# All blocks of a unit's weights as three rounded products, and chunk splits ahead of the last unit's copies

## The chip, the cores and the metric

The kernel runs on one core of a Trainium2 chip. The metric is the device time of one execution in microseconds (us). TensorE (PE in the rows) multiplies matrices; VectorE (DVE), ScalarE (ACT) and GpSimd (POOL) work on the tiles around them; SyncE (SP) issues the loads.

## The reference

One program computes two transformer blocks on 256 rows of 1024 elements. The first block, cut to what matters here:

```
h = rms_norm(x, mix_norm_g) @ w_in                      # 1024 -> 3072
mixed = concat(moba_attention(...), diff_attention(...)) # 8 + 4 heads
x = x + mixed @ w_out
x = x + memory_cross_attention(x, mem, ..., w_cq, w_ck, w_cv, w_co)
x = x + (silu(g @ w_gate) * (g @ w_up)) @ w_down         # g = rms_norm(x, ffn_norm_g), 1024 -> 2816 -> 1024
x = rms_norm(x, final_norm_g)
```

The second block takes x and a context of 256 rows:

```
p_lat = h_lat @ w_in ; p_ctx = h_ctx @ w_in              # norms with modulation from c @ w_ada
o = gla_chunk_scan(...)                                  # gated recurrence, forward and backward
y = sigmoid(ga) * (a @ w_a) + sigmoid(gb) * (bm @ w_b)
x = x + gate * rms_norm(y @ w_o)
x = x + gate * rms_norm(moe_ffn(...))                    # 64 experts, 8 for a row
```

All tensors are float32.

## The kernel before

**Units.** The large products of both blocks are cut into units: 1024 rows of a weight matrix (8 blocks of 128) by 512 columns, 2 MB. There are 6 units of w_in, 4 of w_ck and w_cv (the keys and values of the memory), 2 each of w_out, w_cq and w_co, 11 of gate_up (256 columns of each), 6 of down (groups of 8, 8 and 6 blocks, two halves each), 3 of the context and 11 of the latent rows with the second block's w_in: 47 in all. w_branch and w_out_2, the router and the experts are outside of this. The weights lie in two slots that are used in turn. SyncE loads a unit's weights into a slot when the last product of the unit before it in that slot is done (`sync_unit`, L590 to L597), so a load runs beside the products of one unit.

**Two kinds of products.** A unit writes two PSUM banks, one for each 128 rows of the left operand. Its first two blocks (`WHOLE = 2`) go through as full float32 matmuls (`tensor_unit_whole`, L772), which need nothing but the transposed left operand and the landed weights. The other six go in three chunks of two blocks (`STEP = 2`). For them each operand is split into a rounded high part and a low part, the rest, and three products are taken (L791 high by high, L792 high by low weights, L793 low by high weights), 12 matmuls in a chunk. ScalarE makes the high part of the weights of a chunk (`scalar_chunk`, L1511), VectorE the low part as a difference (`vector_chunk`, L1976). The left operand is split once for all units that use it, six blocks of it: ScalarE L1495 (`scalar_left`), VectorE L1960 (`vector_left`). The hidden rows of the down units are split in three groups (ScalarE L1455).

**Places.** High parts of weights stand in one buffer of six blocks. Chunk c of a unit has a place of its own there, which comes free when the last unit's chunk c is done on TensorE.

**Order.** Each engine runs its instructions in the order in which they are written out by hand: `tensor_program` for TensorE, and a function of the same structure each for ScalarE and VectorE. A unit's splits stand after the last unit's copies out of PSUM or adds to x. Work of other kinds stands on TensorE between a unit's whole part and its first chunk (`middle` in `tensor_unit`): small products for w_ada, the turn of the hidden rows, the turn of the context rows.

**A norm.** ScalarE squares the rows and sums them (L1483), the reciprocal root follows, VectorE scales the rows (`vector_scaled`, L1926), TensorE turns them with the identity (`tensor_turn`, L747), and VectorE (`vector_gained`, L1938) or ScalarE (L1536) reads the turned blocks out into the next left operand.

**Cross attention.** After the softmax of the memory scores on ScalarE (L1593), VectorE takes the reciprocal of the sums (L2100) and copies the turned probabilities (L2104); TensorE multiplies them by the values (L939); the result is turned and becomes the left operand of w_co.

## Time and profile before

| | us |
|---|---|
| median of 3 runs | 1474.03 (1472.63 to 1474.9) |
| the profiled execution, its own time | 1472.86 |
| its span in the trace | 1471.1 |
| PE busy | 1354.0 |
| DVE busy | 480.8 |
| ACT busy | 425.3 |
| mean granted TensorE clock | 0.971 of full speed |

The span is what the trace covers; the execution's own time has 1.76 us more around it. The last product of a split unit ends at 743; the expert stage begins at 936 and fills the rest of the span, and neither it nor what stands between is changed. In the rows further down, a line of a timeline gives start, duration, engine, source line, operation and tiles, a count where neighbours are put together, and in brackets the idle time before it with what ended it. Rows of the page's fifth part give busy time and mean ns of one instruction of a group, then the idle time before it.

### The profile page before, as it was taken

To read this page: it belongs to the slowest core of one execution; us is meant where nothing else is said; L and a number is where in the kernel's file an instruction comes from. 1 tells how busy PE (TensorE), PEld (TensorE's weight loads), DVE (VectorE), ACT (ScalarE), POOL (GpSimd) and SP (SyncE) were. 2 spreads that over 40 slices of the span, in tenths; PEclk is the share of its full clock that TensorE was granted. 3 is DMA by queue.
4 is the path that set the end of the run, shared out by engine and by line. 5 is a ranking of instruction groups with operands and counts; after the bars stand their busy time and mean duration, and the time that the engine had idled before them with its cause. 6 is when DMAs were issued, how large, how long until landed. Compare 5 with 4: busy or idle time off the path is not lost. (4 is left out here: it accounts for less than half of the span.)

```text
span 1471.1 us, 19040 instructions
## 1 busy us (share of the span) xinstructions
PE 1354.0 (92%) x7557; PEld 816.0 (55%) x7558; DVE 480.8 (33%) x806; ACT 425.3 (29%) x733; POOL 30.0 (2%) x60
## 2 busy tenths in 40 slices
PE   6999988899999999899998868999999999999995
PEld 3576666766566676567776435544444444444442
DVE  3314534363323335533555215111221112122212
ACT  4334432343423334443452121011111111111111
POOL 1000000010000001000000010000000000000000
PEclk9999999999999999999999988799999999999998
DMA  8862323346886446355410391289999999999990
GB/s 298 281 218 110 114 87 114 114 172 225 277 284 204 177 158 213 129 186 192 169 76 1 115 381 50 115 346 382 399 392 390 375 383 394 392 396 392 391 389 30
DMA packets 112394, 349.81 MB, mean 238 GB/s; under 512 B 5293, under 2 KB 32419, under 8 KB 104016
## 3 DMA queue, kind: packets, MB, share of 16 engines
q1 hardware_dynamic: 109928, 343.91, 61.6%
q10 hardware_dynamic: 2408, 5.11, 0.9%
q8 instruction: 38, 0.62, 0.2%
q14 instruction: 20, 0.16, 0.0%
HBM read 347.93 MB, written 1.07 MB: 237 GB/s over the span
## 5 line engine op out<-in xcount | busy, mean ns | idle before, releaser
L772 PE MATMUL bank<-weights,act_t 128*128 128x512 f32 x336 | 157.1, 615 | 18.2 <-DVE act_t L1938 9.3
L772 PEld LDWEIGHTS bank<-weights,act_t 128*128 128x128 f32 x336 | 65.3, 198 | 89.3 <-issue 87.6
L1265 PE MATMUL bank<-weights,mem_t 128*32 128x512 f32 (+1 forms) x992 | 113.2, 594 | 0.0
L1265 PE MATMUL bank<-work,mem_t 128*32 128x512 f32 (+1 forms) x992 | 113.2, 594 | 0.0
L2477 DVE TENSOR_TENSOR result_low<-bank,result 128x512 fp32r<-128x512 f32 x64 | 44.3, 692 | 131.9 <-ACT result L1812 131.9
L2471 DVE SCALAR_TENSOR_TENSOR work<-work,small,bank 128x256 f32<-128x256 f32 x32 | 15.4, 481 | 213.0 <-ACT work L1789 213.0
L1976 DVE TENSOR_TENSOR weights_low<-weights,ffn_split_weights_high 128x1024 fp32r<-128x1024 f32 x58 | 68.1, 1220 | 39.9 <-ACT ffn_split_weights_high L1511 39.9
L1511 ACT ACTIVATE ffn_split_weights_high<-weights 128x1024 fp32r<-128x1024 f32 x58 | 58.0, 1049 | 52.7 <-DMA weights<-in_w_down 29.1
L1812 ACT ACTIVATE result<-bank 128x512 fp32r<-128x512 f32 x64 | 38.2, 597 | 109.3 <-PE bank L1280 109.3
L1265 PEld LDWEIGHTS bank<-weights,mem_t 128*32 128x32 f32 (+1 forms) x992 | 31.9, 111 | 67.1 <-issue 66.8
L1265 PEld LDWEIGHTS bank<-work,mem_t 128*32 128x32 f32 (+1 forms) x992 | 31.8, 111 | 67.2 <-issue 66.9
L1247 PE MATMUL bank<-pick_both,token_rows 128*128 128x256 f32 x240 | 60.9, 294 | 7.3 <-DVE pick_both L2450 7.3
L1280 PE MATMUL bank<-work 128*32 128x512 f32 (+1 forms) x496 | 59.3, 600 | 7.1 <-ACT work L1801 7.1
L1789 ACT ACTIVATE work<-bank 128x256 f32<-128x256 f32 x32 | 12.3, 384 | 183.6 <-PE bank L1265 183.6
L1976 DVE TENSOR_TENSOR weights_low<-weights,lat_split_weights_high 128x1024 fp32r<-128x1024 f32 x33 | 38.4, 1219 | 70.6 <-ACT lat_split_weights_high L1511 70.6
L1248 PE MATMUL bank<-pick_both,rows_low 128*128 128x256 f32 x240 | 58.5, 282 | 0.8 <-issue 0.8
L1280 PE MATMUL bank<-side_slot,work 128*32 128x512 f32 (+1 forms) x496 | 58.3, 595 | 0.5 <-ACT work L1801 0.5
L1290 PE MATMUL bank<-result,token_of 128*128 128x512 f32 x128 | 53.8, 420 | 1.4 <-DVE result_low L2477 1.4
L791 PE MATMUL bank<-lat_split_weights_high,lat_split_left_high 128*128 128x512 f32 x132 | 54.5, 413 | 0.1
L791 PE MATMUL bank<-ffn_split_weights_high,ffn_split_left_high 128*128 128x512 f32 x132 | 52.8, 400 | 0.7 <-DVE weights_low L1976 0.7
L1247 PEld LDWEIGHTS bank<-pick_both,token_rows 128*128 128x128 f32 x240 | 45.5, 190 | 12.1 <-issue 11.4
L793 PE MATMUL bank<-ffn_split_weights_high,act_low 128*128 128x512 f32 x132 | 51.5, 390 | 0.0
(392 smaller groups left out, 2339.9 us busy)
## 6 DMA issues: line engine op xcount, KB each, us to landing
work<-in_w_expert_gu SPq DMA_DIRECT2D x32, 2048.0 KB, 11.9
weights<-in_w_expert_gu SPq DMA_DIRECT2D x32, 2048.0 KB, 10.8
weights<-in_w_in SPq DMA_DIRECT2D x20, 2048.0 KB, 8.2
work<-in_w_expert_down SPq DMA_DIRECT2D x32, 1024.0 KB, 9.9
side_slot<-in_w_expert_down SPq DMA_DIRECT2D x32, 1024.0 KB, 7.3
side_slot<-in_w_ada SPq DMA_DIRECT2D x12, 2048.0 KB, 8.7
weights<-in_w_gate SPq DMA_DIRECT2D x11, 1024.0 KB, 5.5
weights<-in_w_up SPq DMA_DIRECT2D x11, 1024.0 KB, 8.1
```

What stands on the lines that cost most here:

```text
L772: mm = pe.e.matmul(k.bank[b][:, :], u.left[:, u.r0 + r, t * P:(t + 1) * P], k.slots[u.slot][:, r, :], start=u.start and r == 0, stop=u.sto ...
L791: pe.e.matmul(k.bank[b][:, :], lh, wh, start=False, stop=False)
L793: mm = pe.e.matmul(k.bank[b][:, :], ll, wh, start=False, stop=final and r == u.kd - 1)
L1247: e.matmul(o, k.token_rows[:, t, cs], flat(k.pick_both, t), start=(t == 0), stop=False)
L1248: mm = e.matmul(o, k.rows_low[:, t, cs], flat(k.pick_both, t), start=False, stop=(t == NT - 1))
L1265: mm = e.matmul(k.bank[b][lo:hi, :], k.gathered[s][:, x, lo:hi], k.gu[s][:, own * k.KD + x, :], start=(x == 0), stop=(x == k.KD - 1))
L1280: mm = e.matmul(k.bank[banks[half]][lo:hi, :], k.exp_hidden_t[o][:, x * P + lo:x * P + hi], k.down[s][:, 2 * own + x, half * UNIT:(half + ...
L1290: e.matmul(b[:, :], k.token_of[o][:, t, :], k.result[o][:, cs], start=False, stop=False, skip_group_check=True)
L1511: act.e.activation(u.split.weights_high[:, c - WHOLE:c - WHOLE + STEP, :], k.slots[u.slot][:, c:c + STEP, :], ACT.Copy).then_inc(act.up(S[ ...
L1812: e.activation(k.result[s][:, half * UNIT:(half + 1) * UNIT], k.bank[n.banks[half]][:, :], ACT.Copy).then_inc(S["moe_high"].sem, 1)
L1976: dve.e.tensor_tensor(low, k.slots[u.slot][:, c:c + STEP, :], high, ALU.subtract).then_inc(dve.up(S["weights_low"]), 1)
L2477: return e.tensor_tensor(k.result_low[o][:, cs], k.bank[b][:, :], k.result[o][:, cs].bitcast(F32), ALU.subtract)
```

## The change

The whole part of a unit goes away: all eight blocks, four chunks, are taken as three rounded products. `tensor_unit_whole` stays for w_out_2 alone. So 47 more chunks are split on ScalarE and VectorE, and the left operand is split in all eight blocks (128 x 2048 elements instead of 128 x 1536).

The buffer of high parts keeps its six blocks, but these are now three places (`RING = 3`) that chunks take in turn by their number: a chunk's rounding waits until the chunk three numbers earlier is done on TensorE.

On ScalarE and VectorE a unit's first two chunks (three at a few places) are split before the last unit's copies or adds, the others after them. On TensorE the `middle` work now follows a unit's first chunk. Some buffers have new offsets.

The core of the diff:

```diff
-WHOLE, STEP = 2, 2
+STEP, RING = 2, 3
...
-            u.whole = kd if split is None else WHOLE
-            for c in range(u.whole, kd, STEP):
+            for c in range(0, 0 if split is None else kd, STEP):
                 chunks += 1
-                u.chunks[c] = chunks, by_chunk.get(c)
-                by_chunk[c] = u
+                place = chunks % RING
+                u.chunks[c] = Chunk(chunks, place * STEP, by_place.get(place))
+                by_place[place] = u.chunks[c]
...
-def tensor_unit(k, pe, name, whole_ready, split_ready, middle=None):
-
-    tensor_unit_whole(k, pe, name, whole_ready)
-    if middle is not None:
-        middle()
+def tensor_unit(k, pe, name, left_ready, middle=None):
+
     for c in k.units[name].chunks:
-        tensor_unit_chunk(k, pe, name, c, split_ready)
...
+        tensor_chunk(k, pe, name, c, left_ready)
+        if c == 0 and middle is not None:
+            middle()
...
-    act.e.activation(split.left_high[:, :, :], left[:, WHOLE:k.KD, :], ACT.Copy).then_inc(act.up(k.S["left_high"]), 1)
+    act.e.activation(split.left_high[:, :, :], left[:, :, :], ACT.Copy).then_inc(act.up(k.S["left_high"]), 1)
...
+def scalar_unit(k, act, name, lo=0, hi=None):
+
     u, S = k.units[name], k.S
...
+    for c in list(u.chunks)[lo:hi]:
+        chunk = u.chunks[c]
+        act.wait_ge(S[f"weights{u.slot}_landed"], u.landed)
+        if chunk.before is not None:
+            act.wait_ge(*chunk.before.done)
...
@@ scalar_program
+        if j < 5:
+            scalar_unit(k, act, ("w_in", j + 1), 0, 2)
         for t in range(NT):
             u = k.uses[("w_in", j), t]
...
     scalar_norm(k, act, "cross", k.x_res, 4)
+    scalar_unit(k, act, ("w_cq", 0), 2, 3)
     scalar_left(k, act, "query", k.act_t, k.query_split, 0, k.uses["cross_turn", 3].emptied)
...
     scalar_left(k, act, "cross", k.act_t, k.cross_split, 0, k.uses["oc_turn", 3].emptied)
+    scalar_unit(k, act, ("w_co", 0), 3)
     act.wait_ge(S["ctx_landed"], 16)
     scalar_norm(k, act, "ctx", k.ctx_rows, 8)
...
@@ down
+        if r0:
+            scalar_unit(k, act, ("down", r0 - KD, 1))
+            scalar_unit(k, act, ("down", r0, 0), 0, 2)
         act.own()
         act.e.activation(k.down_split.left_high[:, ks, :], k.hidden_t[:, ks, :], ACT.Copy).then_inc(act.up(S["left_high"]), 1)
...
@@ scalar_ctx
-    scalar_unit(k, act, ("ctx", 1))
+    scalar_unit(k, act, ("ctx", 1), 0, 2)
     act.wait_ge(*k.uses[("down", 16, 1), 1].emptied)
     scalar_norm(k, act, "final", k.x_res, 8)
+    scalar_unit(k, act, ("ctx", 1), 2)
     act.wait_ge(S["x_final"], NT)
     scalar_norm(k, act, "lat", k.x_res, 10)
-    scalar_unit(k, act, ("ctx", 2))
+    scalar_unit(k, act, ("ctx", 2), 0, 2)
...
```

VectorE's program is changed in the same places. Three stretches show how the rows now stand. First VectorE from the product with w_out to the left operand of w_cq (`mix_split_weights_high` are the high parts for w_out, `cross_split_weights_high` those for w_cq and w_co). Before:

```order
L1960 TENSOR_TENSOR act_low<-act_t,mix_split_left_high 128x1536
L2014 TENSOR_TENSOR x_res<-x_res,bank 128x512 x2
L1976 TENSOR_TENSOR weights_low<-weights,mix_split_weights_high 128x1024 x3
L2014 TENSOR_TENSOR x_res<-x_res,bank 128x512 x2
L1926 TENSOR_SCALAR normed<-x_res,small 128x1024 x2
L1938 TENSOR_TENSOR act_t<-bank,cols 128x4x128 x4
L1960 TENSOR_TENSOR act_low<-act_t,query_split_left_high 128x1536
L1976 TENSOR_TENSOR weights_low<-weights,cross_split_weights_high 128x1024 x6
```

Now:

```order
L2041 TENSOR_TENSOR x_res<-x_res,bank 128x512 x2
L2003 TENSOR_TENSOR weights_low<-weights,mix_split_weights_high 128x1024 x2
L2003 TENSOR_TENSOR weights_low<-weights,cross_split_weights_high 128x1024 x2
L2041 TENSOR_TENSOR x_res<-x_res,bank 128x512 x2
L2003 TENSOR_TENSOR weights_low<-weights,cross_split_weights_high 128x1024
L1956 TENSOR_SCALAR normed<-x_res,small 128x1024 x2
L1968 TENSOR_TENSOR act_t<-bank,cols 128x4x128 x4
L1990 TENSOR_TENSOR act_low<-act_t,query_split_left_high 128x2048
```

Two differences of w_cq 0 have moved ahead of the last add to x (L2014, now L2041), and a third ahead of the norm's scaling (L1926, now L1956).

Then VectorE in the cross attention, from the last maximum of the scores to the left operand of w_co. Before:

```order
L2098 TENSOR_SCALAR small<-small 128x2
L2100 RECIPROCAL small<-small 128x8
L2104 COPY work<-bank 128x512 x4
L2111 TENSOR_TENSOR normed<-bank,small 128x512 x4
L1960 TENSOR_TENSOR act_low<-act_t,cross_split_left_high 128x1536
```

Now:

```order
L2127 TENSOR_SCALAR small<-small 128x2
L2003 TENSOR_TENSOR weights_low<-weights,cross_split_weights_high 128x1024 x3
L2130 RECIPROCAL small<-small 128x8
L2134 COPY work<-bank 128x512 x4
L2141 TENSOR_TENSOR normed<-bank,small 128x512 x4
L1990 TENSOR_TENSOR act_low<-act_t,cross_split_left_high 128x2048
```

Three differences of w_co 0 now stand between the maxima and the reciprocal with its copies.

Last ScalarE, from the exponentials of that softmax (L1593, now L1604) to the squares of the context's norm (`junk,small<-work`). Before:

```order
L1593 ACTIVATE work,small<-bank,small 128x256 x8
L1536 ACTIVATE act_t<-bank 128x4x128 x4
L1495 ACTIVATE cross_split_left_high<-act_t 128x1536
L1483 ACTIVATE junk,small<-work 128x1024 x2
L1511 ACTIVATE cross_split_weights_high<-weights 128x1024 x6
```

Now:

```order
L1604 ACTIVATE work,small<-bank,small 128x256 x8
L1520 ACTIVATE cross_split_weights_high<-weights 128x1024 x3
L1545 ACTIVATE act_t<-bank 128x4x128 x4
L1508 ACTIVATE cross_split_left_high<-act_t 128x2048
L1520 ACTIVATE cross_split_weights_high<-weights 128x1024
L1496 ACTIVATE junk,small<-work 128x1024 x2
L1520 ACTIVATE cross_split_weights_high<-weights 128x1024 x4
```

Four roundings of w_co 0 have moved ahead of the squares, three of them ahead of the copies of the turned blocks.

## Rows read from the trace of the kernel before

**Rows 1.** The page's first part: busy time, share of the span and instructions of each engine

```profile
PE 1354.0 (92%) x7557; PEld 816.0 (55%) x7558; DVE 480.8 (33%) x806; ACT 425.3 (29%) x733; POOL 30.0 (2%) x60
```

**Rows 2.** Timeline of TensorE in the down units: two whole parts in succession

```profile
526.80 3.59 PE L772 MATMUL bank<-weights,work 128*128 128x512 f32 x8
...
538.41 3.17 PE L772 MATMUL bank<-weights,work 128*128 128x512 f32 x7
```

**Rows 3.** Timeline of TensorE in a gate_up unit: the step of three rounded products

```profile
422.46 0.39 PE L791 MATMUL bank<-ffn_split_weights_high,ffn_split_left_high 128*128 128x512 f32 x1
...
423.14 0.39 PE L791 MATMUL bank<-ffn_split_weights_high,ffn_split_left_high 128*128 128x512 f32 x1
```

**Rows 4.** The page's fifth part: one chunk's rounding and difference

```profile
L1976 DVE TENSOR_TENSOR weights_low<-weights,ffn_split_weights_high 128x1024 fp32r<-128x1024 f32 x58 | 68.1, 1220 | 39.9 <-ACT ffn_split_weights_high L1511 39.9
...
L1511 ACT ACTIVATE ffn_split_weights_high<-weights 128x1024 fp32r<-128x1024 f32 x58 | 58.0, 1049 | 52.7 <-DMA weights<-in_w_down 29.1
```

**Rows 5.** Timelines of ScalarE, VectorE and TensorE at the start of w_in 0

```profile
17.30 1.48 ACT L1495 ACTIVATE in_split_left_high<-act_t 128x1536 fp32r<-128x1536 f32 x1 [3.53 <-DVE act_t L1938]
...
18.82 1.76 DVE L1960 TENSOR_TENSOR act_low<-act_t,in_split_left_high 128x1536 fp32r<-128x1536 f32 x1 [1.55 <-ACT in_split_left_high L1495]
...
17.41 5.11 PE L772 MATMUL bank<-weights,act_t 128*128 128x512 f32 x7 [0.87 <-DVE act_t L1938]
```

**Rows 6.** Timeline of TensorE at the start of w_co 0

```profile
295.17 3.67 PE L772 MATMUL bank<-weights,act_t 128*128 128x512 f32 x8 [0.83 <-ACT act_t L1536]
```

**Rows 7.** Timeline of ScalarE in the down units: roundings behind a load

```profile
534.81 2.13 ACT L1511 ACTIVATE ffn_split_weights_high<-weights 128x1024 fp32r<-128x1024 f32 x2 [6.76 <-DMA weights<-in_w_down]
```

**Rows 8.** Loads: destination and source, queue, count, size, median us from issue to landing

```profile
weights<-in_w_in SPq DMA_DIRECT2D x20, 2048.0 KB, 8.2
...
weights<-in_w_down SPq DMA_DIRECT2D x4, 2048.0 KB, 7.8
```

**Rows 9.** Timelines of TensorE and VectorE ahead of w_out 0

```profile
201.96 1.91 PE L747 MATMUL bank<-ident,normed 128*128 128x128 f32 x16
...
203.73 3.50 DVE L1976 TENSOR_TENSOR weights_low<-weights,mix_split_weights_high 128x1024 fp32r<-128x1024 f32 x3 [4.11 <-ACT mix_split_weights_high L1511]
...
207.41 2.48 DVE L1938 TENSOR_TENSOR act_t<-bank,small 128x512 f32<-128x512 f32 x4
```

**Rows 10.** Timelines of VectorE and TensorE in w_in 3

```profile
65.78 2.47 DVE L1938 TENSOR_TENSOR mem_t<-bank,cols 128x512 f32<-128x512 f32 x4
...
68.31 1.30 PE L837 MATMUL bank<-ada_pick,ada_acc 128*128 128x2 f32 x8 [2.37 <-DVE mem_t L1938]
```

**Rows 11.** Timeline of VectorE between w_out and w_cq: the last add to x

```profile
236.39 0.69 DVE L2014 TENSOR_TENSOR x_res<-x_res,bank 128x512 f32<-128x512 f32 x1 [0.67 <-PE bank L793]
```

**Rows 12.** Timelines of ScalarE, VectorE and TensorE in the cross attention

```profile
282.38 0.20 ACT L1593 ACTIVATION_READ_ACCUMULATOR work<-bank,small 128x1 f32 x1
...
296.44 1.04 ACT L1483 ACTIVATE junk<-work 128x1024 f32<-128x1024 f32 x1
...
282.74 2.43 DVE L2104 COPY work<-bank 128x512 f32<-128x512 f32 x4
...
285.22 7.17 PE L939 MATMUL bank<-work 128*128 128x256 f32 x32 [1.93 <-DVE work L2104]
...
300.07 2.26 PE L747 MATMUL bank<-ident,normed 128*128 128x128 f32 x16 [1.23 <-DVE normed L1926]
```

**Rows 13.** Timelines of TensorE and VectorE around ctx 1 and ctx 2

```profile
568.34 3.67 PE L772 MATMUL bank<-weights,mem_t 128*128 128x512 f32 x8 [0.39 <-DMA weights<-in_w_in]
...
580.22 0.75 DVE L1926 TENSOR_SCALAR normed<-x_res,small 128x1024 f32<-128x1024 f32 x1 [0.71 <-POOL small L2575]
```

**Rows 14.** Windows of TensorE: length, busy by engine, PEclk (granted clock), DMA share, GB/s

```profile
208.90:215.70 6.80, 5.66 (x7) 2.52 (x8) 2.75 (x3) 1.48 (x1) 0.00 (x0) 0.50 0.45 176
215.70:224.70 9.00, 9.00 (x39) 7.06 (x38) 0.69 (x1) 2.12 (x2) 0.00 (x0) 1.00 0.00 0
...
598.00:604.80 6.80, 4.07 (x5) 1.86 (x6) 5.18 (x6) 4.18 (x4) 0.00 (x0) 0.50 0.36 136
```

More of the change, by code:

```diff
@@ L714, in earlier @@
                 tensor_turn_hidden(k, pe, j - 1)
-        tensor_unit(k, pe, ("gate_up", j), k.uses["ffn_turn", 3].emptied, (S["left_low"], k.left_at("ffn")), earlier)
+        tensor_unit(k, pe, ("gate_up", j), (S["left_low"], k.left_at("ffn")), earlier)
         if j % 2 or j == k.D_FF // 256 - 1:
@@ L785, in tensor_unit_chunk @@
         b, ts = 2 * u.slot + t, slice(t * P, (t + 1) * P)
-        for r in range(c, c + STEP):
-            wh, wl = u.split.weights_high[:, r - WHOLE, :], k.weights_low[:, u.slot * k.KD + r, :]
-            row = u.r0 + r - u.split.left_skips
-            lh = u.split.left_high[:, row, ts]
-            ll = u.split.left_low[:, u.r0 + r, ts]
-            pe.e.matmul(k.bank[b][:, :], lh, wh, start=False, stop=False)
+        if c == 0:
+            if u.start:
+                x = k.open[b] = k.use((name, t), b)
+                pe.wait_ge(k.emptied[b], x.n - 1)
+            k.uses[name, t] = k.open[b]
+        for r in range(c, c + STEP):
+            wh, wl = u.split.weights_high[:, chunk.at + r - c, :], k.weights_low[:, u.slot * k.KD + r, :]
+            lh, ll = u.split.left_high[:, u.r0 + r, ts], u.split.left_low[:, u.r0 + r, ts]
+            pe.e.matmul(k.bank[b][:, :], lh, wh, start=u.start and r == 0, stop=False)
             pe.e.matmul(k.bank[b][:, :], lh, wl, start=False, stop=False)
@@ L797, in tensor_unit_chunk @@
         mm.then_inc(pe.up(S["chunk_done"]), 1)
-    u.chunks[c] += (pe.last,)
-    u.done = pe.last
+    chunk.done = u.done = pe.last
 def tensor_mem_piece(k, pe, n):
-    name, c = MEM_UNITS[n // 4], STEP * (n % 4)
-    if c == 0:
-        tensor_unit_whole(k, pe, name, k.uses["mem_turn", 3].emptied)
-    else:
-        tensor_unit_chunk(k, pe, name, c, (k.S["left_low"], k.left_at("mem")))
+    tensor_chunk(k, pe, MEM_UNITS[n // 4], STEP * (n % 4), (k.S["left_low"], k.left_at("mem")))
 ROW_UNITS = (4, 5, 10, 11)
@@ L1439, in scalar_program @@
             act.e.activation(k.lb, k.lb, ACT.Sigmoid).then_inc(act.up(S["bound_ready"]), 1)
+        scalar_unit(k, act, ("gate_up", j + 1) if j + 1 < k.D_FF // 256 else ("down", 0, 0), 0, 2)
         for t in range(NT):
@@ L1865, in vector_program @@
     vector_left(k, dve, "query", k.act_t, k.query_split)
-    for j in range(2):
-        vector_unit(k, dve, ("w_cq", j))
+    vector_unit(k, dve, ("w_cq", 0), 3)
+    vector_unit(k, dve, ("w_cq", 1))
     vector_cross_attention(k, dve)
@@ L1891, in vector_program @@
                 dve.up(S["bound_differs"]), 1)
+        vector_unit(k, dve, ("gate_up", j + 1) if j + 1 < k.D_FF // 256 else ("down", 0, 0), 0, 2)
         for t in range(NT):
@@ L1902, in vector_program @@
                             k.down_split.left_high[:, ks, :].bitcast(F32), ALU.subtract).then_inc(dve.up(S["left_low"]), 1)
-        for half in range(2):
-            vector_unit(k, dve, ("down", r0, half))
-            if r0 + kd == k.KF:
-                vector_add_to_x(k, dve, ("down", r0, half), half)
+        vector_unit(k, dve, ("down", r0, 0), 2)
+    vector_unit(k, dve, ("down", r0, 1), 0, 2)
+    vector_add_to_x(k, dve, ("down", r0, 0), 0)
+    vector_unit(k, dve, ("down", r0, 1), 2)
+    vector_unit(k, dve, ("ctx", 1), 0, 2)
+    vector_add_to_x(k, dve, ("down", r0, 1), 1)
     vector_ctx(k, dve)
```

224 lines of the change are left out of this document (122 added, 102 removed).

## The prediction

> **What bounds the kernel now.** The page's first part comes first: TensorE is busy for 92% of the span, VectorE and ScalarE for about a third each [rows 1]. On average, then, TensorE is the bound, and time taken from its products counts. The share says nothing of where TensorE stops, so the timeline of TensorE comes next. Inside a run of units it does not stop at all: a down unit follows its forerunner without a gap [rows 2]. It stops where a new left operand is made (a norm, a turn, the split of the left side), and there the timelines of ScalarE and VectorE show which instruction is late. The program of before uses this: a unit's two whole blocks need only the left operand and the weights, and while they run, the other two engines split the left operand and the first chunk. The whole blocks are dear as work and cheap as cover. The change sells the cover.
>
> **What is gained.** From the start of one unit's whole part to the next is 11.61 us [rows 2]. Three rounded products take 0.68, 0.2267 each [rows 3], so the unit's three chunks of 12 are 36 x 0.2267 = 8.16 and the whole part is 11.61 - 8.16 = 3.45. A fourth chunk is 12 x 0.2267 = 2.72. That is 0.73 less in a unit, and 47 units lose their whole part: 47 x 0.73 = **-34.3**.
>
> Here the trace prices a full matmul of 512 columns at 3.45 / 4 = 0.86, which is 3.8 rounded products. The Trainium skill ("FP8 and Floating Point Precision", TensorE Precision Notes) counts four passes for true FP32. By four, the whole part would be 16 x 0.2267 = 3.63, the gain 0.91 a unit or 42.6 in all, and the forecast 8 us lower; the measured step stands.
>
> **What it costs on ScalarE and VectorE.** 47 further chunk splits are 47 x 1.05 = 49 us on ScalarE and 47 x 1.22 = 57 us on VectorE [rows 4]. Against 425 and 481 busy of 1471 that is room enough, so as work I cost it at nothing. What it costs is in where it stands. Moved buffers cost nothing: no product changes its shape for them.
>
> **The left operand's split comes into the open.** In w_in 0 ScalarE's rounding of six blocks took 1.48, VectorE's difference 1.76, while TensorE's whole products had begun 0.1 after the first of the two [rows 5]. With eight blocks they are (by 0.43 and 0.54 for each 512 more columns, the steps from 1024 to 1536 in rows 4 and 5) 1.93 and 2.30. They follow one another, and the first rounded product needs both. With handovers of some 0.1 that is 4.35 after the moment at which the whole products began. This happens at eight places: w_in 5.3 (its first chunk is split only behind it, 22.7 against 17.41), memory keys 4.1 (here the first chunk's own split behind the turned heads, more than the left side), w_out 4.2, w_cq 4.25, w_co 4.3 (the whole part began at 295.17 [rows 6]), gate_up 4.25, down 4.5, latent units 4.2. Sum **+35.1**. Nothing else is ready for TensorE there, so little of this can be hidden: bounds 32 to 37.
>
> In the down units ScalarE now takes the next group's two chunks ahead of the split of its left side. Those chunks wait for a load, as two do now [rows 7]: 7.8 after its slot came free [rows 8], then 2.13 for two roundings, 1.93 and 2.30 and 0.05 make 14.13, while the unit that covers it lasts 4 x 2.72 = 10.88. That leaves 3.25; the third group with six blocks (1.48 and 1.76) comes to 2.3 with the same load, less with its smaller one, and I take 1.6. **+4.85**, bounds 0 (if the load lands early) and 6.
>
> **Splits that stand ahead of the chain.** An engine's queue is in order, and the trace shows the price of a split in the wrong place: TensorE's turn of 201.96 ends at 203.87, and VectorE reads it out only at 207.41, when three differences of 3.50 together are over [rows 9]. The Trainium skill ("TensorE: Matmul & The Clock Gate", Architectural detail) calls the queues of ScalarE and VectorE strictly first in, first out. By that rule early splits are no free filling, and this trace agrees, with those 3.5 us.
>
> The change puts splits of the next unit ahead of the steps that a norm needs, and they wait for loads that land 7.8 to 8.2 after their slot comes free [rows 8]. The next unit lasts 10.88, the load and one split 8.2 + 1.05 + 1.22 = 10.5: the first chunk is just in time, the second is not.
> - w_in 3: TensorE's small products after the unit's first part wait 2.37 for mem_t [rows 10]. mem_t now stands behind the third unit's last difference, whose rounding waits until a place is free. +2.5.
> - w_cq: the last add to x, now at 236.39 [rows 11], has two differences of w_cq 0 ahead of it, and the norm's scaling a third: 0.95 for the add, 2.45 for the third, whose rounding stands behind the norm's squares on ScalarE. +3.4.
> - w_co: three differences, 3 x 1.22 with their first rounding 1.05 at 282.58, stand ahead of the copies at 282.74, so TensorE's 285.22 becomes 289.7, +4.5. Further on, ScalarE's squares at 296.44 stand behind the fourth chunk's rounding, which takes the first chunk's place and so waits for TensorE to have used it: left side 1.93 + 2.30, chunk 2.72, rounding 1.05. TensorE's turn of 300.07 loses 3.2 beyond what it gains. Together +7.7 [rows 12].
> - ffn norm: ctx 3's last differences and two of gate_up 0 ahead of the scaling, +2.1, by the same load.
> - ctx 1 and 2: ctx 1's load already comes 0.39 late behind a unit of 8.16 plus a whole part [rows 13]; without the cover two splits more are exposed, 2.3. The add to x behind them is 1.75; the third chunk stands behind the final norm's squares, 3.9; ctx 2 behind the scaling at 580.22, 0.75. +8.7.
> - latent units +0.5.
>
> Sum **+24.9**. Bounds: 0, if every such split ends before its norm's input is there, and 32, if loads land a microsecond later. I take the rows as they stand.
>
> **Clock.** After the wait of about 6 us ahead of w_out 0, the granted clock was 0.50 (the lower level, 1.2 GHz) to 215.70, then 1.00 (2.4 GHz) [rows 14]. Five such stretches stand in the trace, the last at 598.00; after its wait TensorE worked 2.9 to 5.7 in each and lost half of that, 2.05 in the mean. Longer idle gives further ones: memory keys 1.0, w_cq 1.2, w_co two of them 4.1, gate_up 0 2.05, down 1.2, ctx 1.7, elsewhere 0.6, less 0.8 at w_out, which has one already. **+11.05**, bounds 0 and 18 (each at 2.9).
>
> **Sum.** -34.3 + 35.1 + 4.85 + 24.9 + 11.05 = +41.6. On the profiled execution's 1472.86 (span 1471.1 and 1.8 around it) that is 1514.5, so **1514**. The median of the runs shown is 1.2 above this execution, which is inside what one may be off.
>
> **Rivals.**
> - *The early splits fit in idle time.* For it: both engines are two thirds idle [rows 1]. Then queue, down and clock terms vanish, and 35.1 - 34.3 leaves +0.8: 1473.7, or 1465 with the larger gain of four passes. It is decided by the landing of a load: two roundings and a difference behind it, 8.2 + 2.1 + 1.22 = 11.5, miss 10.88 by 0.6; from landings below 7.5 they are over when the covering unit ends. Against it: the landings in rows 8, all above that. This is the side that is not slower. 0.10.
> - *Only the open left split counts.* Left and down terms with up to two thirds of the queue's and little of the clock's: 1479 to 1503. For it: some of the queued splits may overlap each other's waits, so that the terms don't add up. 0.13.
> - *The third place brings nothing.* The fourth chunk's rounding waits for the first chunk, so splitting can't run ahead by a whole unit, and with no cover each of some 20 units whose load is late loses 0.4 to 0.9 more, 8 to 18 us; or the low clock stays over the whole of w_co. 1528 to 1545. The change would then not do what it says. For it: 10.5 against 10.88 is thin. 0.13.
> - *The sum as worked out*, 1503 to 1528: 0.62. The last 0.02 lies outside all of them.
>
> **How the numbers follow.** The forecast is the likeliest case, 1514. The range takes it whole, most of the second rival and the lower part of the third: 1486 to 1532 leaves some 0.2 out. A measurement of this kernel tells 0.2%, 2.9 us, from no change. Faster by more: 0.05 (half of the first rival); within: 0.05 (its other half); slower: 0.90.
>
> **What would show it.** In the profile of after: full matmuls of split units gone, and a steady gate_up unit at 10.9 to 11.1 from start to start, not 11.6 (if it stays at 11.6 the loads bind). Ahead of the first rounded product of w_cq, w_co, gate_up and the latent units, a wait on VectorE's low part of the left side, 4 to 5 longer than the old wait. The cp copies after the cross softmax 4 to 5 later against the last softmax read than now. More stretches at 0.50. Summed up along the program, after should be behind by about 6 at the end of attention, 16 at w_cq 0, 31 at w_co 0, 37 at gate_up 0, gain some 7 through gate_up, be 36 behind at the end of down, 45 at ctx 2 and 42 at the last latent unit. It would be wrong if these lags grew without waits (products slower), or if the waits before the norms are no longer than now.

## The result and the profile after

The changed kernel takes 1521.18 us (median of 4, 1520.19 to 1522.73) against 1473.78 for the kernel before in the same comparison: 1.0327 times as long, 95% interval 1.0311 to 1.0342. That is 47.4 us slower; foretold were 41.6 more and 1514, range 1486 to 1532. The profiled execution has a span of 1518.6, 47.5 above that of before.

TensorE's busy time fell by 13, its share from 92% to 88%, while VectorE and ScalarE have 66 and 60 more [rows 1]; most of that is the 47 chunks, 58.1 and 50.5 by the lengths of their instructions. The page's first part of after, and the granted clock in its 40 slices:

```profile
PE 1340.9 (88%) x7745; PEld 867.1 (57%) x7746; DVE 546.5 (36%) x853; ACT 484.9 (32%) x780; POOL 25.9 (2%) x60
...
PEclk9999988979999989989999896899999999999998
```

The last latent unit ends at 743.05 in the kernel before and at 791.22 after, so 48 us have come together by there; the rest, which isn't changed, takes 728 and 727. Windows from the start to that end (columns: length, busy of TensorE, of its weight loads, VectorE, ScalarE and GpSimd, then granted clock, DMA share, GB/s), of before and of after:

```profile
0.00:743.10 743.10, 689.79 (x2905) 479.45 (x2907) 297.76 (x394) 282.80 (x437) 20.97 (x44) 0.98 0.54 185
```

```profile
0.00:791.30 791.30, 677.29 (x3094) 531.09 (x3096) 363.50 (x441) 342.33 (x484) 16.82 (x44) 0.94 0.50 174
```

TensorE stood still for 743.1 - 689.8 = 53.3 before and for 791.3 - 677.3 = 114.0 now. So 60.7 more of idle time is there, and less busy time by 12.5, though a good deal of that busy time now ran at the lower of the two clock levels. The same view over the stretches that the trace records at a granted clock of 0.50 gives, as its last row, five stretches before:

```profile
sum 24.00, PE 19.61 PEld 9.95 DVE 13.06 ACT 9.17 POOL 0.97; mean PE 3.92 PEld 1.99 DVE 2.61 ACT 1.83 POOL 0.19
```

and fourteen after, two of them at w_cq:

```profile
249.40:256.20 6.80, 3.65 (x16) 3.27 (x16) 4.95 (x7) 0.73 (x1) 0.62 (x2) 0.50 0.46 173
259.60:266.40 6.80, 5.46 (x13) 4.33 (x14) 1.24 (x1) 0.00 (x0) 0.00 (x0) 0.50 0.01 2
...
sum 98.70, PE 65.99 PEld 51.40 DVE 45.95 ACT 14.60 POOL 1.71; mean PE 4.71 PEld 3.67 DVE 3.28 ACT 1.04 POOL 0.12
```

TensorE worked 19.6 and 66.0 us in them. The start of the program comes on top. A trace records the clock only from some point on (21.17 before, 17.27 after, 28.05 in the run co_order below), and the windows count what lies ahead of it as full. The steps of the products show that it was not. In co_order this is w_in 0, by the windows and by the timeline:

```profile
22.70:27.60 4.90, 4.87 (x12) 3.80 (x12) 2.25 (x2) 0.00 (x0) 0.00 (x0) 1.00 1.05 394
```

```profile
23.32 0.63 PE L796 MATMUL bank<-weights_low,in_split_left_high 128*128 128x512 f32 x1
23.75 0.63 PE L797 MATMUL bank<-in_split_weights_high,act_low 128*128 128x512 f32 x1
24.17 0.63 PE L795 MATMUL bank<-in_split_weights_high,in_split_left_high 128*128 128x512 f32 x1
```

These products step by 0.43, where 0.23 is the step at the full rate [rows 3]. In the kernel before, seven records of w_in 0's whole part took 5.11 [rows 5], where eight of w_co 0's took 3.67 [rows 6]. So the work ahead of the record, 7.9 before and 4.1 after, is counted here as done at the lower level too, which makes 27.5 and 70.1.

A product takes nearly twice as long there (0.43 for 0.23), so half of that work is what the low clock costs: 13.75 and 35.05. What is left, busy time counted at the full rate, is 689.79 - 13.75 = 676.0 and 677.29 - 35.05 = 642.2. These three parts are the whole result: **idle +60.7, low clock +21.3, work at full rate -33.8**, together +48.2.

Where TensorE waits, by the view of its waits after (waited for, sum, times, longest):

```profile
PE bank L795 <- issue: 43.1, 6, 11.6
PE bank L752 <- DVE normed L1956: 25.1, 5, 11.4
PE bank L795 <- DVE weights_low L2003: 17.9, 8, 6.2
...
PE bank L938 <- DVE work L2134: 6.3, 1, 6.3
...
PE bank L836 <- DVE mem_t L1968: 4.8, 1, 4.8
```

"issue" in the first row names nothing, and the timeline gives it away: these are the first rounded products of a unit with a new left operand, which wait for VectorE's low part of it (further down, the difference of 320.38 ends at 322.67, and the product begins at 322.77).

### The profile page after: what moved, and what is told of

Its sections match the earlier page's. It is cut to its first block and busy times, and to the rows that moved or that the text cites. A ratio compares the mean times of both kernels' runs of the same rounds, so it can differ in the third digit from the quotient of the medians.

```text
span 1518.6 us, 19503 instructions
## 1 busy us (share of the span) xinstructions
PE 1340.9 (88%) x7745; PEld 867.1 (57%) x7746; DVE 546.5 (36%) x853; ACT 484.9 (32%) x780; POOL 25.9 (2%) x60
## 3 DMA queue, kind: packets, MB, share of 16 engines
q10 hardware_dynamic: 2408, 5.11, 0.9%
HBM read 347.93 MB, written 1.07 MB: 230 GB/s over the span
## 5 line engine op out<-in xcount | busy, mean ns | idle before, releaser
L2003 DVE TENSOR_TENSOR weights_low<-weights,ffn_split_weights_high 128x1024 fp32r<-128x1024 f32 x78 | 94.6, 1224 | 136.7 <-ACT ffn_split_weights_high L1520 136.7
L1520 ACT ACTIVATE ffn_split_weights_high<-weights 128x1024 fp32r<-128x1024 f32 x78 | 81.8, 1056 | 109.7 <-PE bank L797 71.2
L795 PE MATMUL bank<-lat_split_weights_high,lat_split_left_high 128*128 128x512 f32 x176 | 70.9, 403 | 14.0 <-issue 11.6
L2003 DVE TENSOR_TENSOR weights_low<-weights,lat_split_weights_high 128x1024 fp32r<-128x1024 f32 x44 | 53.3, 1224 | 67.6 <-ACT lat_split_weights_high L1520 67.5
L795 PE MATMUL bank<-ffn_split_weights_high,ffn_split_left_high 128*128 128x512 f32 x176 | 71.3, 405 | 5.6 <-issue 5.6
L796 PE MATMUL bank<-weights_low,ffn_split_left_high 128*128 128x512 f32 x176 | 69.7, 396 | 0.0
L797 PE MATMUL bank<-ffn_split_weights_high,act_low 128*128 128x512 f32 x176 | 69.7, 396 | 0.0
L797 PE MATMUL bank<-lat_split_weights_high,act_low 128*128 128x512 f32 x176 | 69.5, 395 | 0.0
L796 PE MATMUL bank<-weights_low,lat_split_left_high 128*128 128x512 f32 x176 | 69.5, 395 | 0.0
L1520 ACT ACTIVATE lat_split_weights_high<-weights 128x1024 fp32r<-128x1024 f32 x44 | 45.9, 1057 | 59.6 <-PE bank L797 31.9
L1279 PE MATMUL bank<-side_slot,work 128*32 128x512 f32 (+1 forms) x496 | 58.3, 595 | 0.5 <-ACT work L1820 0.5
## 6 DMA issues: line engine op xcount, KB each, us to landing
work<-in_w_expert_gu SPq DMA_DIRECT2D x32, 2048.0 KB, 11.7
```

What stands on the lines that cost most here:

```text
L795: pe.e.matmul(k.bank[b][:, :], lh, wh, start=u.start and r == 0, stop=False)
L796: pe.e.matmul(k.bank[b][:, :], lh, wl, start=False, stop=False)
L797: mm = pe.e.matmul(k.bank[b][:, :], ll, wh, start=False, stop=final and r == u.kd - 1)
L1279: mm = e.matmul(k.bank[banks[half]][lo:hi, :], k.exp_hidden_t[o][:, x * P + lo:x * P + hi], k.down[s][:, 2 * own + x, half * UNIT:(half + ...
L1520: act.e.activation(u.split.weights_high[:, chunk.at:chunk.at + STEP, :], k.slots[u.slot][:, c:c + STEP, :], ACT.Copy).then_inc(act.up(S["w ...
L2003: dve.e.tensor_tensor(low, k.slots[u.slot][:, c:c + STEP, :], high, ALU.subtract).then_inc(dve.up(S["weights_low"]), 1)
```

## Experiments

Each kernel was run beside the kernel before. In this table "end" is where the last latent unit ends in the profiled execution, and the three parts are worked out as above from each trace.

| kernel | median us | end | idle | worked at the lower clock | work at full rate |
|---|---|---|---|---|---|
| before | 1473.8 | 743.1 | 53.3 | 27.5 | 676.0 |
| after | 1521.2 | 791.2 | 114.0 | 70.1 | 642.2 |
| left2 | 1490.9 | 758.3 | 91.0 | 48.9 | 642.8 |
| order | 1488.9 | 758.6 | 93.0 | 47.7 | 641.7 |
| left2_order | 1471.0 | 740.2 | 75.4 | 46.8 | 641.4 |
| fill | 1509.6 | 780.1 | 84.4 | 49.6 | 670.9 |
| cover | 1477.2 | 745.7 | 75.3 | 44.8 | 648.0 |
| early_only | 1477.3 | 749.3 | 58.3 | 31.9 | 675.0 |
| co_order | 1503.2 | 776.1 | 102.9 | 63.2 | 641.5 |
| cover_order | 1463.9 | 728.5 | 66.0 | 27.8 | 648.5 |
| best | 1449.1 | 716.8 | 57.2 | 22.6 | 648.3 |
| best_sp | 1453.8 | 722.2 | 59.8 | 28.9 | 647.9 |

The last column bears out that half is the right share: in the five kernels that have rounded products alone it is 641.4 to 642.8, though their work at the lower clock goes from 46.8 to 70.1. The profiled execution is not always the middle one: that of early_only lies 2.4 above its median, those of left2 and cover_order 3 below.

### The left operand's split in two pieces (left2)

```diff
-    act.e.activation(split.left_high[:, :, :], left[:, :, :], ACT.Copy).then_inc(act.up(k.S["left_high"]), 1)
+    for ks in (slice(0, STEP), slice(STEP, k.KD)):
+        act.e.activation(split.left_high[:, ks, :], left[:, ks, :], ACT.Copy).then_inc(act.up(k.S["left_high"]), 1)
...
-    pe.wait_ge(*left_ready)
+    pe.wait_ge(left_ready[0], left_ready[1] - (c == 0))
```

VectorE's difference and the down groups are cut in the same way.

> The changed kernel with the left operand's split in two pieces: blocks 0 and 1 first, then the other six; the first chunk waits for the first piece alone. Theory (cover lost at the left split): at seven places the wait ahead of the first rounded product falls from 4.2 to 5.3 beyond the old one to about 1.4, that is 2.9 less each, 20; the two later down groups give 3 to 5; stretches at the low clock shrink behind it, some 8. 1521 - 33 = 1488. Rival (the queue order alone makes the loss): the second chunk then waits for what the first did not, and the time stays above 1510.

Measured: 1490.94, 30.2 less than the changed kernel, ratio to before 1.0127 (1.0106 to 1.0148). The view of TensorE's waits:

```profile
PE bank L795 <- issue: 25.8, 6, 8.7
PE bank L752 <- DVE normed L1959: 24.7, 5, 11.4
```

The six waits without a name fall from 43.1 to 25.8, 2.9 each, while the waits for scaled rows stay as they were. The second chunk did not take the wait over. The rival falls.

### The order put back (order)

```diff
 scalar_program
-    scalar_unit(k, act, ("w_cq", 0), 0, 2)
     act.wait_ge(*k.uses[("w_out", 1), 1].emptied)
     scalar_norm(k, act, "cross", k.x_res, 4)
-    scalar_unit(k, act, ("w_cq", 0), 2, 3)
+    scalar_unit(k, act, ("w_cq", 0), 0, 3)
...
-    scalar_unit(k, act, ("w_co", 0), 3)
     act.wait_ge(S["ctx_landed"], 16)
     scalar_norm(k, act, "ctx", k.ctx_rows, 8)
+    scalar_unit(k, act, ("w_co", 0), 3)
...
 vector_cross_attention
-    vector_unit(k, dve, ("w_co", 0), 0, 3)
     dve.wait_ge(*k.uses["c_scores", M_HEADS - 1].emptied)
...
             dve.empties(u), 1)
+    vector_unit(k, dve, ("w_co", 0), 0, 1)
```

The other places are changed alike.

> The changed kernel with the early splits moved behind the steps of the chain at six places (mem_t in w_in 3; w_cq; w_co; ffn norm; ctx 1 and 2; left splits of the down groups 2 and 3 ahead of the next unit's chunks). All blocks still as rounded products, left split in one piece. Theory (splits that stand ahead of the chain cost 18 to 23 of the idle time, the low clock some 8 more): 1521 - 30 = 1491, with TensorE's wait ahead of L938 of the profile after back from 6.3 to about 2 and the one for mem_t from 4.8 to about 2.4. Rival (only the open left split counts): 1515 to 1521.

Measured: 1488.9, 32.3 less, ratio 1.0108 (1.0091 to 1.0124). Now it is the other way round:

```profile
PE bank L795 <- issue: 43.8, 6, 11.6
...
PE bank L752 <- DVE normed L1959: 17.1, 4, 11.4
```

The open left split stays whole, 43.8; the waits for scaled rows lose 8, the one ahead of L938 is 1.93 again, and the one ahead of L836 is gone. At that last place, w_in 3, the wait has only moved: mem_t comes in time, but TensorE now waits ahead of w_in 4, 4.36 for the 4.80.

```profile
83.01 0.50 PE L795 MATMUL bank<-in_split_weights_high,in_split_left_high 128*128 128x512 f32 x1 [4.36 <-DVE weights_low L2006]
```

So both causes are there, of about equal size, and neither is the other's shadow.

### Both (left2_order)

The edits of the two diffs above together.

> Both edits of the two runs before. Theory (the terms add up, and the clock's share goes with them): 1521 - 20 - 23 - 18 = 1460, that is faster than the kernel before. Rival (the terms overlap, or the third place binds instead and a late load shows in every unit): 1475 to 1490. Rival (loads bind without whole blocks): the steady gate_up unit would stand above 11.3 from start to start.

Measured: 1470.95, ratio 0.9975 (0.9962 to 0.9988): just faster than before, but 50 less than the changed kernel where the parts gave 62.5 one by one. The table says where the 12 went (14.5 between the profiled executions). Idle time: 23.0 and 21.0 alone, 38.6 together, an overlap of 5, 3 of it in the two later down groups, which either edit heals. Work at the lower clock: 21.2 and 22.4 alone, 23.3 together, so at half 10.6 + 11.2 against 11.7, an overlap of 10. At w_cq, for one, the changed kernel works 9.1 at the lower clock in two stretches, behind the wait for the norm and behind the one for the left split (249.4 and 259.6, above). With the left split in two pieces one stretch with 3.7 is left; with the order put back it is one long stretch with 8.4, and with both edits one with 7.6. I had added the clock's shares as if each wait had its own.

### Filling the wait (fill)

```diff
+    if c == 0 and name in FILL:
+        tensor_whole_part(k, pe, name, stop=True)
...
+        for r in range(WHOLE):
+            pe.e.matmul(in_blocks(k.bank[b], 4), k.ident[:, :], k.ident[:, :].unsqueeze(1).to_broadcast([P, 4, P]),
```

> The changed kernel with four full float32 products of a constant written to the bank ahead of the first rounded product at the eight places with a new left operand; they are overwritten, so they do no work, and keep TensorE busy for 3.5 us of its wait. Theory (the low clock behind longer waits costs about 22 in the changed kernel): the waits stay, but most of the stretches at the low clock behind them go or shrink: 10 to 15 less, 1508. Rival (the clock is a by-product and costs nothing by itself): 1521, or slower where a filling outlasts its wait.

Measured: 1509.55, 11.6 less, ratio 1.0243 (1.0223 to 1.0262). At w_co 0 the fill lasted 3.67, and the first rounded product came 0.67 behind it:

```profile
315.78 3.67 PE L775 MATMUL bank<-ident 128*128 128x512 f32 x8 [0.83 <-ACT act_t L1570]
320.12 0.47 PE L820 MATMUL bank<-cross_split_weights_high,cross_split_left_high 128*128 128x512 f32 x1 [0.67 <-DVE act_low L2015]
320.43 0.40 PE L821 MATMUL bank<-weights_low,cross_split_left_high 128*128 128x512 f32 x1
320.66 0.39 PE L822 MATMUL bank<-cross_split_weights_high,act_low 128*128 128x512 f32 x1
```

From the second on, the products step by 0.23, where the same ones of the changed kernel step by 0.43 (323.33 to 323.76, further down). All told 29.6 of idle time became 28.7 of useless work (counted at the full rate), and the end still moved by 11.1, since work at the lower clock fell by 20.5, half of which is 10.3. Counted another way, eight fills of 3.45 to 3.67 are 28 to 29, as much as the idle time that they took, so 9 to 11 of the 11.1 are left for the clock. So the low clock costs that by itself, and it is no by-product. The Trainium skill ("TensorE: Matmul & The Clock Gate", HAM oscillation — how this bites in real kernels) reckons the penalty of a throttled time as half of it. This run agrees if that time is TensorE's work in it, 10.3 for 20.5; by the length of the recorded stretches, 98.7 in the changed kernel and 58.0 here, half of the difference would be 20, and the run does not show that.

### Whole parts where the left operand is new (cover)

```diff
+COVER = [('gate_up', 0), ('lat', 7), ('w_ck', 0), ('w_co', 0), ('w_cq', 0), ('w_in', 0), ('w_out', 0)]
...
-            for c in range(0, 0 if split is None else kd, STEP):
+            for c in range(WHOLE if name in COVER else 0, 0 if split is None else kd, STEP):
...
+    if name in COVER:
+        tensor_whole_part(k, pe, name)
+        if middle is not None:
+            middle()
```

> The changed kernel with the whole part given back to the one unit at each of seven places that has a new left operand (w_in 0, w_ck 0, w_out 0, w_cq 0, w_co 0, gate_up 0, latent 7); the left operand's six later blocks are split first, the first two behind the whole part. 40 units stay without whole part, the early order stays. Theory (cover lost): all of the open left split goes, 4.2 to 5.3 at seven places = 31, less 0.73 x 7 = 5 of gain, and some 9 of the low clock: 1521 - 35 = 1486, a little below the run with two pieces (1491). Rival (order decides there): 1500 or more.

Measured: 1477.21, 44 less and 9 better than foretold, ratio 1.0024 (1.0014 to 1.0034). Idle time falls by 38.7 where I had 31. Of the 7.7 over it 6.6 lie in the down groups, whose left split is in two pieces in this kernel too, which I had left out of the sum: the waits at the start of the three groups, 5.25, 3.33 and 1.84 in the changed kernel, are 2.37, 1.07 and 0.39. Work at the lower clock falls by 25.3, so 12.7 for the clock where I had 9. With full-rate work up by 5.8 for the seven whole parts, that is the 45.5 by which the end moves. So the seven whole parts take back 32 of idle time, about what the open left split had cost at those places, and with the two pieces in the down groups the kernel is back within 0.3% of the time of before, though the early order is kept.

### The early order alone (early_only)

```diff
-            for c in range(0, 0 if split is None else kd, STEP):
+            for c in range(WHOLE, 0 if split is None else kd, STEP):
...
-    act.e.activation(split.left_high[:, :, :], left[:, :, :], ACT.Copy).then_inc(act.up(k.S["left_high"]), 1)
+    act.e.activation(split.left_high[:, WHOLE:k.KD, :], left[:, WHOLE:k.KD, :], ACT.Copy).then_inc(act.up(k.S["left_high"]), 1)
```

Every unit's whole part stands ahead of its chunks again. Where the changed kernel splits a unit's first two chunks early, only the one that is left of them is.

> The other way round: every unit keeps its whole part, and the left split its six blocks, as in the kernel before; only the early order and the three places in turn of the changed kernel are taken over. Theory (splits ahead of the chain cost by themselves): the differences ahead of the copies in the cross attention 2.5 to 3.5, w_cq about 2, ctx 3, ffn 1, with some clock behind them: 1474 + 12 = 1486, 1480 to 1490. Rival (the early order hurts only where no whole part covers it): 1474 within 3.

Measured: 1477.25, ratio 1.0026 (1.0016 to 1.0035), some 4 us: less than the theory's 12, and more than the rival's nothing. The units tell why it is neither. The wait that I had priced is there:

```profile
PE bank L967 <- DVE work L2164: 5.1, 1, 5.1
```

That is 5.1 where 1.93 stood [rows 12], and from the end of w_cq 1 to the start of w_co 0 the kernel loses 5.2, at ctx 1 and 2 another 5.1, and from the end of w_out 1 to the end of w_cq 1 another 1.6. That is the theory's 12. But the kernel also gives something back elsewhere, which the theory did not have: 3.3 up to the end of w_out 1 (the waits for mem_t and ahead of w_out 0 are 1.1 shorter each), 1.6 in the down units, 1.2 in the gate_up and latent units. At the end of the latent units 6.2 remain, in an execution that lies 2.4 above the median. So the early order costs about 12 at the places where it stands ahead of a chain. Whether the 6 earned elsewhere are due to it or to the three places in turn is not shown: both are in this kernel.

### The order at one place (co_order)

```diff
-    scalar_unit(k, act, ("w_co", 0), 3)
     act.wait_ge(S["ctx_landed"], 16)
     scalar_norm(k, act, "ctx", k.ctx_rows, 8)
+    scalar_unit(k, act, ("w_co", 0), 3)
...
-    vector_unit(k, dve, ("w_co", 0), 0, 3)
     dve.wait_ge(*k.uses["c_scores", M_HEADS - 1].emptied)
```

The three differences follow behind the copies, as in the run with all places.

> The changed kernel with the order put back at one place, the cross attention and w_co 0: three differences behind the copies of the probabilities, the fourth rounding behind the squares of the context's norm. Theory: the wait ahead of the product with the values falls from 6.3 to 1.9, that ahead of the context's turn from 4.0 to about 1.2, and one or two of the low stretches at 304, 321 and 331 go with them: 7.2 and some 4 of the clock, 1521 - 11 = 1510. Rival (the forecast's term of 7.7 without a clock): 1514.

Measured: 1503.16, 18 less and 7 better than foretold, ratio 1.0206 (1.0191 to 1.022). The wait ahead of L938 is back:

```profile
PE bank L938 <- DVE work L2134: 1.9, 1, 1.9
```

At the end of w_co 0 the kernel is 13.3 ahead of the changed one, where I had 11: idle time up to there is 8.8 less (the wait ahead of the context's turn went altogether), and with 8.9 less work at the lower clock the other 4.5 are the clock's. At the end of the latent units it is 15.2; the last 2.8 of the 18 lie in the unchanged rest, which took 724.6 in this profile and 727 to 731 in all others. That part is not explained here.

### Cover and order (cover_order), and three waits less (best)

The first down unit joins the seven, the order is that of the run with all places, and in w_in 0:

```diff
+    scalar_unit(k, act, ("w_in", 0), 0, 2)
     scalar_left(k, act, "w_in", k.act_t, k.in_split, 0, k.uses["mix_turn", 3].emptied)
-    scalar_unit(k, act, ("w_in", 0), 0, 2)
```

> Whole parts at eight places (those seven and the first down unit), early splits moved behind the chain at all six places, and in w_in 0 the first chunk's split ahead of the left one. 39 units without whole part. Theory (cover where the left operand is new, order where a chain runs, rounded products elsewhere): the gain of 39 x 0.73 = 28 comes through except for what is bound by loads (w_in 3 and 4, ctx 1) and the start of down, together 6: 1474 - 22 = 1452. Rival (the loads, not cover and order, hold the rest back): 1465 to 1471, no better than two pieces with order.

Measured: 1463.9, ratio 0.9942 (0.9925 to 0.9958), 12 short of what I expected. Three lines of its trace show one wait that I had missed. ScalarE and TensorE between w_in 0 and w_in 1:

```profile
29.81 1.06 ACT L1529 ACTIVATE junk<-work 128x1024 f32<-128x1024 f32 x1 [7.06 <-DMA work<-in_mem]
...
33.56 1.99 ACT L1564 ACTIVATE in_split_weights_high<-weights 128x1024 fp32r<-128x1024 f32 x2
```

```profile
35.92 0.80 PE L825 MATMUL bank<-in_split_weights_high,in_split_left_high 128*128 128x512 f32 x1 [5.41 <-DVE weights_low L2063]
```

ScalarE's squares of the memory rows waited 7.06 for a load, and the splits of w_in 1 stood behind them. In the kernel before, that unit's whole part had covered it. It is one more early split behind something late. The next run moves those splits ahead, and in w_cq 0 and gate_up 0 the first difference ahead of the left one:

```diff
+            scalar_unit(k, act, ("w_in", 1), 0, 2)
             act.wait_ge(S["mem_landed"], 16)
             scalar_norm(k, act, "mem", k.mem_rows, 2)
```

> The run with whole parts at eight places and the order put back, with three waits of its trace taken away: the first two chunks of w_in 1 are split ahead of the memory's norm (which waits for a load; TensorE waited 5.4 there, some 3.8 more than needed), and in w_cq 0 and gate_up 0 the first chunk's difference stands ahead of the left one (1.9 each, 1.2 of it taken away). Theory: 1464 - 6 = 1458, w_in 1 starts at 32 instead of 36. Rival (the wait for the loads of w_in 3 and 4 takes back what w_in 1 gains, since it ends at the same time whatever comes before): 1461 to 1463.

Measured: 1449.08, ratio 0.9841 (0.9821 to 0.9861), 24 us faster than the kernel before and 15 better than the run ahead of it (12 between the two profiled executions), where I had foretold 6. Idle time, 57.2, is close to the 53.3 of before, work at the lower clock is 4.8 less, and the 27.7 less of full-rate work are nearly the whole gain (39 x 0.73 = 28.5). Against the run ahead of it 8.8 of idle time and 5.2 of work at the lower clock are gone. The rival falls: w_in 1 starts at 29.96 instead of 35.92, and the wait at w_in 4 behind it is 4.75, as in the run ahead of it (4.70), so the 6 were not taken back there:

```profile
77.17 0.80 PE L825 MATMUL bank<-in_split_weights_high,in_split_left_high 128*128 128x512 f32 x1 [4.75 <-DVE weights_low L2065]
```

### A load moved ahead (best_sp)

```diff
         sync_unit(k, sp, ("w_in", j))
+        if j == 4:
+            sync_bias(k, sp)
         if j < 5:
             sync_ada(k, sp, j - 1)
-        if j == 3:
-            sync_bias(k, sp)
```

> The same, and the load of w_in 4 issued ahead of the store and the spread of the bias rows, which stood before it in SyncE's queue, so that the load landed 15 after its issue and TensorE waited 4.7. Theory (w_in 3 and 4 are bound by what is queued at the loads there): 4 to 5 less than the run without it, 1453. Rival (the DMA engines are full there and the order of the issues changes nothing): within 1 of it.

Measured: 1453.75, ratio 0.9875 (0.9853 to 0.9896): 4.7 slower than without it in the median, though the two intervals overlap. The wait at w_in 4 is gone, and the load behind the bias rows is now the late one:

```profile
83.35 1.08 PE L854 MATMUL bank<-side_slot,silu_c 128*32 128x512 f32 x4 [6.90 <-DMA side_slot<-in_w_ada]
```

6.90 in place of 4.75. Neither theory nor rival holds: the order of the issues does change something, it chooses who waits.

## Why the prediction was right, step by step

These rows of the timelines after, TensorE's first, answer to those ahead of the prediction:

```profile
23.01 0.79 PE L795 MATMUL bank<-in_split_weights_high,in_split_left_high 128*128 128x512 f32 x1 [6.19 <-DVE weights_low L2003]
...
73.52 1.87 PE L836 MATMUL bank<-ada_pick,ada_acc 128*128 128x2 f32 x8 [4.80 <-DVE mem_t L1968]
...
252.20 3.65 PE L752 MATMUL bank<-ident,normed 128*128 128x128 f32 x16 [6.93 <-DVE normed L1956]
...
306.32 9.38 PE L938 MATMUL bank<-work 128*128 128x256 f32 x32 [6.28 <-DVE work L2134]
...
322.77 0.77 PE L795 MATMUL bank<-cross_split_weights_high,cross_split_left_high 128*128 128x512 f32 x1 [5.12 <-issue]
323.33 0.63 PE L796 MATMUL bank<-weights_low,cross_split_left_high 128*128 128x512 f32 x1
323.76 0.63 PE L797 MATMUL bank<-cross_split_weights_high,act_low 128*128 128x512 f32 x1
...
332.16 3.65 PE L752 MATMUL bank<-ident,normed 128*128 128x128 f32 x16 [4.04 <-DVE normed L1956]
...
376.38 0.77 PE L795 MATMUL bank<-ffn_split_weights_high,ffn_split_left_high 128*128 128x512 f32 x1 [5.58 <-issue]
...
568.67 0.47 PE L795 MATMUL bank<-ffn_split_weights_high,hidden_high 128*128 128x512 f32 x1 [3.33 <-DVE hidden_low L1929]
...
627.20 0.50 PE L795 MATMUL bank<-ffn_split_weights_high,ctx_left_high 128*128 128x512 f32 x1 [3.19 <-DVE weights_low L2003]
...
653.39 0.77 PE L795 MATMUL bank<-lat_split_weights_high,lat_split_left_high 128*128 128x512 f32 x1 [11.62 <-issue]
...
667.00 0.39 PE L795 MATMUL bank<-lat_split_weights_high,lat_split_left_high 128*128 128x512 f32 x1
...
677.88 0.39 PE L795 MATMUL bank<-lat_split_weights_high,lat_split_left_high 128*128 128x512 f32 x1
```

In the kernel before, TensorE at w_cq, gate_up and the latent units:

```profile
240.11 3.36 PE L747 MATMUL bank<-ident,normed 128*128 128x128 f32 x16 [3.76 <-DVE normed L1926]
...
337.08 3.67 PE L772 MATMUL bank<-weights,act_t 128*128 128x512 f32 x8 [1.36 <-DVE act_t L1938]
...
600.73 4.43 PE L772 MATMUL bank<-weights,act_t 128*128 128x512 f32 x5 [7.16 <-DVE act_t L1945]
```

VectorE of after ahead of 306.32 and of 322.77, and ScalarE ahead of 332.16:

```profile
300.31 3.50 DVE L2003 TENSOR_TENSOR weights_low<-weights,cross_split_weights_high 128x1024 fp32r<-128x1024 f32 x3 [2.03 <-ACT cross_split_weights_high L1520]
...
303.84 2.43 DVE L2134 COPY work<-bank 128x512 f32<-128x512 f32 x4
...
320.38 2.29 DVE L1990 TENSOR_TENSOR act_low<-act_t,cross_split_left_high 128x2048 fp32r<-128x2048 f32 x1 [3.94 <-ACT cross_split_left_high L1508]
```

```profile
318.36 1.91 ACT L1508 ACTIVATE cross_split_left_high<-act_t 128x2048 fp32r<-128x2048 f32 x1
328.17 1.06 ACT L1520 ACTIVATE cross_split_weights_high<-weights 128x1024 fp32r<-128x1024 f32 x1 [7.89 <-PE bank L797]
329.13 1.04 ACT L1496 ACTIVATE junk<-work 128x1024 f32<-128x1024 f32 x1
```

- **The gain: right.** Two units start at 667.00 and 677.88, 10.88 apart, 0.73 less than 11.61 [rows 2]. (The gate_up units, which the forecast had named, hold other work too and stand 13.8 to 15.8 apart.) Foretold 34.3; full-rate work fell by 33.8. The Trainium skill ("FP8 and Floating Point Precision", TensorE Precision Notes) counts four passes for a full float32 product; the 42.6 worked out from that is not what this run shows.
- **The open left split: right.** w_in 6.19 in place of 0.87 [rows 5], w_co 5.12 for 0.83 [rows 6], gate_up 5.58 for 1.36, latent 11.62 for 7.16: 4.2 to 5.3 more at seven of the eight places and 3.9 at the memory keys, 35.0 together, foretold 35.1. The run with two pieces shows that the split is what they wait for.
- **The down groups: right.** 3.33 and 1.84, foretold 3.25 and 1.6. (The five terms that I put at 14.13 add up to 14.21.)
- **Splits ahead of the chain: right in kind, 3 too much.** mem_t 2.4 more than before [rows 10]; w_cq 6.93 for 3.76, so 3.2; the copies at 303.84 behind three differences, 6.28 for 1.93 [rows 12], so 4.35; the context's turn 4.04 for 1.23, 2.8, because the squares of 329.13 stand behind a rounding that waited 7.89 for TensorE; ffn 1.6; ctx 1 and 2 5.0, where I had 8.7; latent units 2.4, where I had 0.5. Sum 21.7, foretold 24.9. At ctx I had added four terms, and only two waits stand there, 2.17 and 3.19 in place of 0.39 [rows 13]. These three groups make 61.9; less 1.4 for the first differences of w_cq and gate_up, which no longer come late by themselves, that is 60.5 of the 60.7 by which idle time grew.
- **The clock: the term that was mis-sized.** Foretold 11.05, measured 21.3. I took 2.05 for a fresh stretch (the mean of the five recorded ones is 1.96: half of 3.92), and gave one to most places. The record has nine more, and in each of the fourteen TensorE works 4.7 on average. By place: w_co 7.8 in three stretches, where I had 4.1 in two; w_cq 3.1 in two (1.2); ctx 3.4 (1.7); gate_up 0 3.1 (2.05); memory keys 1.7 (1.0). The recorded stretch of after at w_in 0 is not new, since the whole part of before ran at the lower level there too. The bounds that I gave for this term, 0 and 18, were too narrow at the upper end. The rows of 322.77 to 323.76 show it at work: 0.63 for a product that takes 0.39 at full rate, and a step of 0.43.
- **Some luck.** The waits came out 4 below the forecast and the clock 10 above it. So the total is nearer than its parts.
- **The lags on the way** came as foretold, with the clock's surplus on top: attention +7.0 (foretold 6), w_cq 0 +17.5 (16), w_co 0 +34.4 (31), gate_up 0 +40.5 (37), 6.2 won through gate_up (7), end of down +41.2 (36), ctx 2 +48.2 (45), last latent unit +48.2 (42).
- **The rivals.** That early splits would fit in idle time is refuted by the order run: both engines have the time, and the splits still stood in the way. That the loads bind is refuted by the steady 10.88. That terms overlap, my second rival, is true of undoing them, as the run with both edits shows, and was not true of suffering them: there, but for ctx, the terms do add up. My third rival, that the third place brings nothing, shows only in three of the latent units, with waits of 0.6 to 1.0, and in the three low stretches at w_co; its 1528 to 1545 did not follow from its own 8 to 18 us, which on 1514 make 1522 to 1532.

What stays open: the 2.8 in the unchanged rest of co_order, and what earns the 6 in early_only. Of the 15 between cover_order and best, the profiled executions show 12: that of cover_order lies 3 below its median.

## What to carry to other kernels

Dear work that needs nothing but what is already there can be the cover under which the operands of the next work are made; take it out where operands are old, and keep it where they are new: here whole parts at eight of 47 places, with the splits behind the chain and those of w_in 1 ahead of a wait for a load, turn +3.3% into -1.6%. Before a step is moved ahead in an engine's queue, look at what it waits for itself, since all that stands behind it waits for that too. And price a new wait on TensorE with the slow products that follow it, once for waits that stand close together.

## What was not expected of the hardware

- A quarter of what the change cost was the clock, 21.3 beside 60.7 of idle time: TensorE worked 70.1 of 677 us at the lower level, 66.0 of them in fourteen recorded stretches, against 27.5 of 690, 19.6 of them in five. Keeping it busy with useless products for 29.6 us of its waits made the kernel 11.6 us faster.
- Moving the load of w_in 4 ahead of the bias rows' transfers in the same queue took a wait of 4.75 away and made one of 6.90 elsewhere.
- 47 more roundings and differences hardly slowed any of them: 1.06 and 1.22 us for a chunk after, 1.05 and 1.22 before [rows 4].
